# Block 0 of a retention and gating layer: the input scale folded into head 0's key, query and z weights, on 8 cores

**Profiler page.** The page is one execution under the profiler, slowest core; times in us unless marked ns, Lnnn a source line. Parts: engine busy times, 40 slices in busy tenths (PEclk is TensorE's granted clock), DMA queues, the critical chain, the costliest instruction groups (busy, mean ns, idle before and its releaser), DMA issues.

```text
span 822.1 us, 14784 instructions; the slowest of 8 cores (818.7 to 822.1 us)
## 1 busy us (share of the span) xinstructions
PE 772.1 (94%) x4555; PEld 424.8 (52%) x4640; DVE 440.6 (54%) x747; ACT 413.0 (50%) x891; POOL 324.8 (40%) x415
## 2 busy tenths in 40 slices
PE   0488999999999999999999999999999999999997
PEld 0345656775766666655544445544444444444443
DVE  2247767787877879754524659951111111111676
ACT  6487576778667776876536663321111111111444
POOL 5024425842763467056613366524243412211000
PEclk9999999999999999999999999999999999999999
DMA  8999572225214312751057041001334122210596
GB/s 222 171 228 180 93 118 49 40 41 102 40 28 86 70 27 47 123 103 26 16 103 180 1 69 35 1 26 41 89 78 103 60 42 51 52 52 1 185 300 231
DMA packets 50075, 72.11 MB, mean 88 GB/s; under 512 B 36560, under 2 KB 36688, under 8 KB 48592
## 3 DMA queue, kind: packets, MB, share of 16 engines
q0 software_dynamic: 5760, 29.62, 20.9%
q1 hardware_dynamic: 44096, 41.29, 18.9%
q10 hardware_dynamic: 144, 0.26, 0.1%
HBM read 84.00 MB, written 8.40 MB: 112 GB/s over the span
## 4 chain that ended last, share of the span: by engine, by line
PE 88%; DMA 6%; ACT 2%; issue 1%; DVE 1%; POOL 1%; SPq 0%; ACTq 0%; DVEq 0%; POOLq 0%
PE ps L357 60%; PE ps L527 10%; PE ps L668 7%; PE ps L570 7%; DMA sb_wm<-wm 4%; DMA sb_xs<-x 3%; PE ps L587 2%; PE ps L634 2%; PE ps L757 1%; PE ps L469 1%; ACT sb_junk L807 1%; PE ps L418 0%; DVE sb_xb L1137 0%; POOL sb_wm L1474 0%; DVE sb_rtmp L1190 0%
## 5 line engine op out<-in xcount | busy, mean ns | idle before, releaser
L1434 DVE TENSOR_TENSOR sb_sga<-ps,sb_sga 128x512 f32<-128x512 f32 x32 | 22.1, 692 | 178.0 <-ACT sb_sgb L1098 178.0
L357 PE MATMUL ps<-sb_hxT,sb_w4s 128*128 128x512 bf16 x502 | 115.0, 379 | 0.5
L1097 ACT ACTIVATE sb_sga<-ps 128x512 f32<-128x512 f32 x32 | 19.1, 597 | 179.2 <-PE ps L357 179.2
L1633 POOL TENSOR_TENSOR sb_mT<-sb_sga,sb_sgb 128x512 bf16<-128x512 f32 x32 | 40.4, 1262 | 158.1 <-DVE sb_sgb L1435 158.1
L527 PE MATMUL ps<-sb_hxT,sb_wh 128*128 128x512 bf16 x361 | 86.6, 379 | 0.8
L357 PEld LDWEIGHTS ps<-sb_hxT,sb_w4s 128*128 128x128 bf16 x512 | 50.0, 98 | 60.2
L1498 POOL TENSOR_TENSOR sb_qfb<-sb_q,sb_qdec 128x256 bf16<-128x256 bf16 x64 | 43.0, 672 | 79.0 <-DVE sb_kS L1228 57.9
L1484 POOL TENSOR_TENSOR sb_k<-sb_rtmp 128x512 bf16<-128x512 f32 x32 | 41.3, 1309 | 82.6 <-DVE sb_rtmp L1190 82.6
L570 PE MATMUL ps<-sb_hxT,sb_wh 128*128 128x512 bf16 x246 | 62.2, 379 | 0.5
L357 PE MATMUL ps<-sb_wh,sb_hxT 128*128 128x256 bf16 x512 | 61.6, 275 | 0.4
L357 PE MATMUL ps<-sb_yaT,sb_w4s 128*128 128x512 bf16 x251 | 59.9, 379 | 0.3
(11 more groups left out here) (164 smaller groups left out, 1427.3 us busy)
## 6 DMA issues: line engine op xcount, KB each, us to landing
sb_xs<-x SPq DMA_DIRECT2D x32, 512.0 KB, 7.8
sb_wh<-wh POOLq DMA_DIRECT2D x16, 512.0 KB, 9.5
sb_w4s<-w POOLq DMA_DIRECT2D x8, 1024.0 KB, 9.5
y<-sb_xs SPq DMA_DIRECT2D x15, 512.0 KB, 3.8
sb_wm<-wm POOLq DMA_DIRECT2D x12, 512.0 KB, 20.0
sb_wst<-wout SPq DMA_DIRECT2D x8, 512.0 KB, 7.0
sb_wU<-wB POOLq DMA_DIRECT2D x1, 2048.0 KB, 16.6
sb_wV<-wB POOLq DMA_DIRECT2D x1, 2048.0 KB, 15.4
```

The source lines that it names most:

```text
L357: last = pe.matmul(out, l, r, start=(i == 0), stop=(i == len(pairs) - 1))
L1633: pool.tensor_tensor(out=mT[:, dtile, tb * 512:(tb + 1) * 512], in0=sga[n % 2][:], in1=sgb[n % 2][:], op=ALU.add).then_inc(m_done.sem, 1)
```

**Timings so far.**

- time, median of 3: 823.47 us (822.31 to 975.31)
- the profiled execution's own time: 823.87 us
- its span, slowest core (all: 818.7 to 822.1): 822.1 us
- TensorE busy: 772.1 us (94%)
- VectorE, ScalarE, GpSimd busy: 440.6, 413.0, 324.8 us
- TensorE's share of the chain that ended last: 88%
- DMA's share of that chain: 6%

**Computes.**

```python
def reference(x, c, ctx, ...):            # x (8, 2048, 1024), ctx (8, 256, 1024)
    sh_x, sc_x, gt_x = split(silu(c) @ w_mod + b_mod, 3)       # per sample; the same of c_ctx for ctx
    hx = rms_norm(x, norm_g) * (1.0 + sc_x) + sh_x
    hc = rms_norm(ctx, norm_g) * (1.0 + sc_c) + sh_c
    kc, vc = heads(hc @ w_in[:, k]), heads(hc @ w_in[:, v])
    s_f, s_b = context_states(kc, vc)     # the start states of both directions
    q, k, v, z_a, u, v_g, z_b, g_a, g_b = split(hx @ w_in)     # 9 x 1024 columns, 4 heads of 256
    q, k = axial_rope(q / 16), axial_rope(k)
    ret = scan_forward(q, k, v, s_f) + scan_backward(q, k, v, s_b)   # chunks of 128
    y_a = group_norm(ret) * silu(z_a)
    y_b = spatial_gating(gelu(u), layer_norm(gelu(v_g))) * silu(z_b)
    merged = sigmoid(g_a) * (y_a @ w_proj_a) + sigmoid(g_b) * (y_b @ w_proj_b)
    return rms_norm(x + gt_x * (merged @ w_out))
```

**Change tried.** Head 0's k, q (blocks 0 and 1) and z (blocks 0 and 1) are multiplied from rows that are normalized but neither scaled nor shifted: xnT, which VectorE copies from the transposes. VectorE multiplies the weights by the scale instead (wkq, wz). The shift enters as a constant for each output column, which TensorE makes by multiplying the weights with the shift column (pe_bias); it is added in the rotation of k and q and in z's Silu. The pieces of w_mod are packed anew: the first 4 hold scale only, the next 4 shift only, in four buffers used twice, and z's weights are fetched between the two sets. ScalarE copies the twelve raw products from PSUM to SBUF. hxT of blocks 0 and 1, which v and all later stages use, is made from xnT when the shift is there. The z of blocks 0 and 1 goes to the start stage; the q of blocks 2 and 3 leaves it and becomes filler of head 0's backward sweep, with its rotation there too. Ten matmuls whose result is not used stand ahead of the first piece. The loads of x tiles 8 to 17 wait for piece 7 to land, not for the product of piece 5; two tiles share one root.

The diff, cut to its core:

```diff
-    wm = [m.take(f"wm{i}", [128, 2, 8, 128], BF16) for i in range(4, 8)]
-    m = Cursor(nc, tb_at)
-    wm = [m.take(f"wm{i}", [128, 2, 8, 128], BF16) for i in range(4)] + wm
+    raw = [m.take(f"raw{i}", [128, 2, 512], F32) for i in range(4)]
+    m = Cursor(nc, ring_at + 3 * 8192)
+    wkq = m.take("wkq", [128, 2, 8, 256], BF16)
+    wz = m.take("wz", [128, 8, 256], BF16)
+    xnT = Cursor(nc, tb_at).take("xnT", [128, 8, 1024], BF16)
...
+    raw_units = [(0, 0, "k"), (0, 0, "q"), (0, 1, "k"), (0, 1, "q")]
+    qk_order = raw_units + [(0, 2, "k"), (0, 3, "k"), (0, 2, "q"), (0, 3, "q")] + qk_units[8:]
+    rope_units = [(0, 0, "k"), (0, 1, "k"), (0, 0, "q"), (0, 2, "k"), (0, 1, "q"), (0, 3, "k"), (0, 2, "q"),
+                  (0, 3, "q")] + qk_units[8:]
     rope_halves = [u + (f,) for u in rope_units for f in range(2)]
 
-    hx_dve = {0: (0, 2, 4, 6), 2: (4, 5), 3: (0, 1, 4, 5), 4: (0, 1, 4, 5)}
+    hx_dve = {2: (0, 1, 4, 5), 3: (0, 1, 4, 5), 4: (0, 1, 4, 5)}
+    x_slot = list(range(8)) + [0, 1, 2, 3, 4, 8, 0, 1, 2, 3]
+    x_after = {8: 0, 9: 1, 10: 2, 11: 3, 12: 4, 13: 7, 14: 8, 15: 9, 16: 10, 17: 11}
...
+    def raw_bank(i):
+
+        return (0, 1, 2, 3, 4, 5, 6, 0, 1, 2, 3, 4)[i]
...
-    def pe_xtk(pe, kt):
-
-        if kt == 0:
+    def pe_xtk(pe, t):
+
+        if t == 0:
             pe.wait_ge(ident_set.sem, ident_set[0])
-        for t in range(8):
-            if kt == 0:
-                pe.wait_ge(xb_done.sem, xb_done[t])
-            last = pe.transpose(psb(6)[:, t * 128:(t + 1) * 128], xb[t][:, kt * 128:(kt + 1) * 128], ident[:])
+        pe.wait_ge(xb_done.sem, xb_done[t])
+        for kt in range(8):
+            last = pe.transpose(psb(t)[:, kt * 128:(kt + 1) * 128], xb[t][:, kt * 128:(kt + 1) * 128], ident[:])
         last.then_inc(xtk_done.sem, 1)
+
+    def pe_warm(pe):
+
+        pe.wait_ge(xn_done.sem, xn_done[5])
+        for i in range(10):
+            pe.matmul(ps[0][:], ident[:], xnT[:, 0, 0:512], start=True, stop=True)
...
-        src = hxd_done if kt in hx_dve[0] else hxa_done
-        pe.wait_ge(src.sem, src[0, kt])
-        if kt < 7:
-            pe_xtk(pe, kt + 1)
+        pe.wait_ge(ab_done.sem, ab_done["weights", kt // 2])
         for b, s in ((0, "k"), (0, "q"), (1, "k")):
             w = 1 if s == "k" else 0
-            if kt == 0 and b == 0:
...
-                last = pe.matmul(ps[pair_bank(0, b, s) + half][:], wh[:, w, kt, half * 128:(half + 1) * 128],
-                                 hxT[:, kt, b * 512:(b + 1) * 512], start=(kt == 0), stop=(kt == 7))
+                last = pe.matmul(ps[pair_bank(0, b, s) + half][:], wkq[:, w, kt, half * 128:(half + 1) * 128],
+                                 xnT[:, kt, b * 512:(b + 1) * 512], start=(kt == 0), stop=(kt == 7))
             if kt == 7:
                 last.then_inc(qk_mm.sem, 1)
-
-    def pe_pair0(pe, b, s):
-
-        bank = pair_bank(0, b, s)
-        w = 0 if s == "q" else 1
+        pe.matmul(ps[6][:], wkq[:, 0, kt, 0:128], xnT[:, kt, 512:1024], start=(kt == 0), stop=(kt == 7))
+
+    def pe_q1(pe):
+
+        pe.wait_ge(raw_out.sem, raw_out[0])
+        group(pe, ps[0][:], [(wkq[:, 0, kt, 128:256], xnT[:, kt, 512:1024]) for kt in range(8)]).then_inc(qk_mm.sem, 1)
+
+    def pe_zraw(pe, t):
+
+        dt, tb = divmod(t, 2)
+        if t == 0:
+            pe.wait_ge(ab_done.sem, ab_done["wz"])
+        pe.wait_ge(raw_out.sem, raw_out[t + 1])
+        group(pe, ps[t + 1][:], [(wz[:, kt, dt * 128:(dt + 1) * 128], xnT[:, kt, tb * 512:(tb + 1) * 512])
+                                 for kt in range(8)]).then_inc(z_mm.sem, 1)
+
+    def pe_bias(pe):
+
+        pe.wait_ge(ab_done.sem, ab_done["shift", 7])
+        for i in range(6):
+            w, half = (1, 0, 3)[i // 2], i % 2
+            last = group(pe, ps[7][:, 32 + i:33 + i],
+                         [(wh[:, w, kt, half * 128:(half + 1) * 128], bcb[:, kt:kt + 1]) for kt in range(8)])
+        last.then_inc(mod_mm.sem, 1)
+
+    def pe_k0(pe, b):
...
+    def pe_fill0(pe, n, i):
+
+        if i == 0:
+            if n == 0:
+                pe.wait_ge(rope_mul.sem, rope_mul[0, 3, "k", 1])
+            elif n in (2, 3):
+                pe.wait_ge(ctx_out.sem, ctx_out[0, n - 2])
+            elif n == 4:
+                pe.wait_ge(rope_mul.sem, rope_mul[0, 2, "q", 1])
+            elif n == 6:
+                pe.wait_ge(rope_mul.sem, rope_mul[0, 3, "q", 1])
+        if n < 4:
+            w, half, b = 0, n % 2, 2 + n // 2
+        else:
+            w, half, b = 3, n // 2 - 2, 2 + n % 2
+        for kt in range(4 * i, 4 * i + 4):
+            last = pe.matmul(ps[n % 4][:], wh[:, w, kt, half * 128:(half + 1) * 128], hxT[:, kt, b * 512:(b + 1) * 512],
+                             start=(kt == 0), stop=(kt == 7))
+        if i == 1 and n >= 4:
+            last.then_inc(z_mm.sem, 1)
+        elif i == 1 and half == 1:
+            last.then_inc(qk_mm.sem, 1)
...
-        pe_z(pe, h, 0, 0)
-        pe_z(pe, h, 0, 1)
+        fill = pe_z if h > 0 else lambda pe, h, n, i: pe_fill0(pe, n, i)
+        fill(pe, h, 0, 0)
+        fill(pe, h, 0, 1)
         pe_s0(pe, h, 1)
         pe_s0(pe, h, 0)
-        pe_z(pe, h, 1, 0)
-        pe_z(pe, h, 1, 1)
+        fill(pe, h, 1, 0)
+        fill(pe, h, 1, 1)
         for c in range(NT - 1, 0, -1):
             pe_kvb(pe, h, c)
             if c >= 4:
-                pe_z(pe, h, 2 + (NT - 1 - c) // 2, (NT - 1 - c) % 2)
+                fill(pe, h, 2 + (NT - 1 - c) // 2, (NT - 1 - c) % 2)
...
+        for t in range(8):
+            pe_xtk(pe, t)
+        pe_warm(pe)
         pe_mod(pe, 0)
-        pe_xtk(pe, 0)
-        for kt in range(8):
-            if kt < 7:
-                pe_mod(pe, kt + 1)
-            pe_first(pe, kt)
-        pe_pair0(pe, 1, "q")
+        pe_first(pe, 0)
+        for j in range(1, 4):
+            pe_mod(pe, j)
+            pe_first(pe, 2 * j - 1)
+            pe_first(pe, 2 * j)
+        pe_first(pe, 7)
+        pe_q1(pe)
+        pe_zraw(pe, 0)
+        pe_mod(pe, 4)
+        pe_zraw(pe, 1)
+        pe_mod(pe, 5)
+        pe_zraw(pe, 2)
+        pe_zraw(pe, 3)
+        pe_mod(pe, 6)
+        pe_mod(pe, 7)
+        pe_bias(pe)
         pe_v0(pe, 0)
-        pe_xtr(pe, 2, 0)
-        pe_v0(pe, 1)
-        pe_xtr(pe, 2, 1)
-        pe_pair0(pe, 2, "k")
-        pe_pair0(pe, 2, "q")
+        pe_v0(pe, 1, [0])
+        for t in range(8, 12):
+            pe_xtr(pe, t)
+        for t in range(8, 12):
+            pe_xtr(pe, t)
+        pe_v0(pe, 1, [1])
+        pe_k0(pe, 2)
         pe_v0(pe, 2, [0])
-        pe_xtr(pe, 3, 0)
-        pe_xtr(pe, 3, 1)
+        for t in range(12, 16):
+            pe_xtr(pe, t)
         pe_v0(pe, 2, [1])
-        pe_pair0(pe, 3, "k")
-        pe_pair0(pe, 3, "q")
+        pe_k0(pe, 3)
         pe_v0(pe, 3, [0])
-        pe_xtr(pe, 4, 0)
-        pe_xtr(pe, 4, 1)
+        for t in range(16, 18):
+            pe_xtr(pe, t)
         pe_v0(pe, 3, [1])
...
+    def act_raw(act, i):
+
+        if i < 8 and i % 2 == 0:
+            act.wait_ge(qk_mm.sem, qk_mm[raw_units[i // 2]])
+        elif i >= 8:
+            act.wait_ge(z_mm.sem, z_mm[0, i - 8])
+        dst = raw[raw_slot[raw_units[i // 2]]][:, i % 2, :] if i < 8 else zst[:, i - 8, :]
+        act.activation(out=dst, in_=ps[raw_bank(i)][:], func=AF.Copy).then_inc(raw_out.sem, 1)
...
+    def act_z0(act, zn):
+
+        if zn < 4:
+            dt, tb = divmod(zn, 2)
+            act.wait_ge(ab_done.sem, ab_done["bias"])
+            act.wait_ge(raw_out.sem, raw_out[8 + zn])
+            act.activation(out=yaT[:, dt, tb * 512:(tb + 1) * 512], in_=zst[:, zn, :], func=AF.Silu,
+                           bias=kqz[:, 4 + dt:5 + dt]).then_inc(z_out.sem, 1)
+        else:
+            dt, tb = zn // 2 - 2, 2 + zn % 2
+            act.wait_ge(z_mm.sem, z_mm[0, zn])
+            act.activation(out=yaT[:, dt, tb * 512:(tb + 1) * 512], in_=ps[zn % 4][:],
+                           func=AF.Silu).then_inc(z_out.sem, 1)
...
-    def dve_ab(dve, j):
+    def dve_xn(dve, t):
+
+        dve.wait_ge(xtk_done.sem, xtk_done[t])
+        dve.tensor_copy(out=xnT[:, :, t * 128:(t + 1) * 128],
+                        in_=psb(t)[:].rearrange("p (a b) -> p a b", a=8)).then_inc(xn_done.sem, 1)
+    def dve_scale(dve, j):
...
+        for kt in (2 * j, 2 * j + 1):
+            last = dve.scalar_tensor_tensor(out=acol[:, :, kt], in0=ps[7][:, 2 * kt:2 * kt + 2],
+                                            scalar=b1col[:, kt:kt + 1],
+                                            in1=colv[:, 24 + kt:25 + kt].broadcast_to([128, 2]), op0=ALU.add,
+                                            op1=ALU.mult)
+        last.then_inc(ab_done.sem, 1)
+        if j == 0:
+            dve.wait_ge(d_wh[1].sem, d_wh[1][0])
+            dve.wait_ge(d_wh[0].sem, d_wh[0][0])
+        dve.wait_ge(ab_done.sem, ab_done["scale", j])
+        for kt in (2 * j, 2 * j + 1):
```

(248 more changed lines are left out.)

80 lines of the change are left out of this document (36 added, 44 removed).

**Forecast.** From about 20 to 60 us TensorE was taken to be bound by the pieces of w_mod. The sum was 823.5 - 7 (start stage) + 3 (backward sweep) = 819.5 us; predicted 819 us, range 811 to 827.

**Outcome.** Slower: a run takes 3.2% more time than it did.

The changed kernel takes 849.39 us (848.31 to 850.33), the one before 822.89 us in the same comparison: a ratio of 1.0325, 95% interval 1.0305 to 1.0345. It is slower by 26.5 us. In some executions the cores of one die run at a lower granted clock and take longer (the kernel before once took 975.31 us); medians here count every execution, ratios and intervals leave these out. The profiled execution's own time is 850.33 us, the span of its slowest core 849.3 us, 27.2 us more than the 822.1 us of before. TensorE's mean granted clock on that core is 0.976 of full speed, against 0.997.

A forecast was written before the change was run, and what follows sets the result against it.

The forecast's parts named there:

- start stage: Up to the ctx products: 32 matmuls of q of blocks 2 and 3 leave it, taking 7 us off.
- fetches that move closer to their use: Gate pieces and head 1's weights, fetched closer to their use: 0 to 3 us, not in the sum.
- the rotations begin near 59 us: Start stage: rotations wait for the bias column and begin near 59 us, estimated for last piece and bias products.
- 32 us of work: VectorE in the start stage: 12 rotation halves 16.3 us, ten tile scalings, some 5 us of copies; about 32 us.
- The price of a rotation operation: VectorE's rotation halves in the start stage: two operations each, taken at 0.68 us per operation.
- Four rotation halves beside the recurrence: Backward sweep: four halves of 1.36 us on VectorE each delay the recurrence some 1.0 us, partly hidden; 3 us back.
- The strongest way to a slower kernel: Start stage gains nothing, sweep loses 4 us to stalls on late rotations and fetches: 827 us; no chance of its own.

**Why the prediction missed: one transpose shared the DMA engines with six weight fetches, and the start stage grew longer.**

The forecast was 819 us, 4 us faster, in a range of 811 to 827 us; measured were 849.39 us, 26.5 us slower. Two steps failed. The start stage, up to the first product of ctx, was to end 7 us earlier and ended 7.8 us later, a miss of 14.8 us. And fetches that move closer to their use, which the sum took at nothing, made TensorE stand still at the head of the first backward sweep: 17.1 us. The first was enough by itself: with the stall taken away and nothing else the kernel still took 833.09 us, above the range.

**The main cause.** The first backward sweep can't begin before the transposed copy (kn) of the rotated k of block 3 is in SBUF. In GpSimd's order the first two gate pieces of w_mod stood ahead of the rotation of that k; the change moved them behind it, because their buffers now hold the two ctx tiles. So all four gate pieces, and head 1's first weights behind them, are in flight while the transpose is. Before, the transpose was issued between two pairs of pieces and had the engines to itself: the DMA view of the kernel before, 94 to 98 us, shows this.

```profile
q1 hardware_dynamic: 1088, 0.26, 32.4%
q0 software_dynamic: 1, 0.00, 0.0%
...
sb_kn<-sb_k SPq DMA_TRANSPOSE x2, 2.5
```

In the kernel after, 104 to 130 us:

```profile
q0 software_dynamic: 863, 3.15, 83.7%
q1 hardware_dynamic: 1088, 0.26, 10.1%
...
sb_kn<-sb_k SPq DMA_TRANSPOSE x2, 20.6
```

With the pieces in flight the last half of it stands 25.24 us in the chain, and TensorE waits 16.9 us. With the pieces held back until the transpose had landed, the stall was gone and the kernel took 833.09 us (1.0101, 1.0070 to 1.0133) instead of 849.39 us; with only the order of the pieces and that k's rotation changed in the old kernel, it took 841.59 us instead of 824.81 us and waited 16.2 us at the same place. This is 17.1 of the 27.4 us by which the part up to the first forward step grew. The forecast had a term for this step, fetches that move closer to their use, at 0 to 3 us, and its sum took it at 0. That term failed, and it failed in kind as well: I looked for pieces that come too late for their own users, which none did, and not for a small transfer that they slow down.

**How the transpose is slowed.** It moves 0.26 MB in 1088 packets of 240 bytes, the fetches 3.15 MB in 863 packets of 3.65 KB (104 to 130 us). By engine, of 16, that is 68 packets of the one and 54 of the other, and the transpose ends only when the fetches do. In the middle of the wait, 118 to 120 us, the two go one for one:

```profile
q0 software_dynamic: 98, 0.39, 95.9%
q1 hardware_dynamic: 98, 0.02, 9.3%
```

Two fetches of head 1's weights that were issued 6 us after the transpose still delayed it, so it isn't a queue in order of issue. The Trainium skill, "DMA: Bandwidth & Descriptors", section "Queues, rings and completion order", says that each DMA engine goes round the queues that have work, a packet at a time. The trace agrees, with 98 and 98 packets in these 2 us. So this transfer, in small packets, got as many turns and hence hardly any of the bandwidth: 0.02 MB beside 0.39 MB. This doesn't account for the whole wait: from 111 to 113 us only 25 packets of both queues were handled, and why isn't shown.

**The start stage.** It was to end 7 us earlier, since the 32 matmuls of q of blocks 2 and 3 leave it; it ended 7.8 us later. The matmuls did leave: from the first product of k of block 2 to the first ctx product the kernel after needs 23.0 us, before it needed 25.4 us. But that is only 2.4 of the 7 us, because TensorE's busy time there fell by 6.1 us (from 23.8 to 17.7 us) and its idle time grew by 3.6 us (from 1.6 to 5.2 us), nearly all of it in waits for VectorE's tile scalings, which stand behind the rotations in VectorE's order. And the stretch began 10.3 us later (83.39 us, not 73.09 us). Two terms were too small there:

- The forecast let the rotations begin near 59 us; they began at 64.60 us, 5.6 us later, and before the change at 55.13 us. Every rotation now waits for the last shift piece (landed by 59.9 us; before, the product of the last piece ran at 51.92 us), for its two column steps and for 48 products of the shift with the weights. Releasing the first fetches earlier again, by x tile 2 and not 4, gave back 1.6 us of it; the rest, with z's weights ahead of the shift pieces as a likely part, was not taken apart.
- It gave VectorE 32 us of work behind that, without a pause; ctx was ready 40.9 us after the rotations began (105.5 us). Its busy time there is 34.8 us:

```profile
64.60:105.54 40.94, 34.82 (x46) 0.84 0.49 116
```

So 2.8 us of the 8.9 us are work and 6.1 us are waits, for which the forecast had no term; 2.6 us of these were for a root of ScalarE, the others for TensorE. Part of TensorE's time is the clock: the granted clock was 0.5 (1.2 GHz) from 76 to 84 us, behind a stretch (72 to 76 us) in which it had been busy 1.5 of 4 us, and there 16 products of v took 3.6 us, where 1.9 us is usual. With the 5.6 us above, the 8.9 us are 14.5 of the 14.8 us by which this stage missed its forecast.

The price of a rotation operation, 0.68 us, came from rows whose input lay in PSUM. The raw rows lie in SBUF, as does the cos and sin table, and in this form the operation and GpSimd's sum hold each other up, as the timeline of VectorE in the kernel after shows (start us, us):

```profile
65.93 0.75 DVE L1344 SCALAR_TENSOR_TENSOR sb_rtmp<-sb_raw,sb_kqz,sb_rope 128x512 f32<-128x512 f32 x1
66.59 1.76 DVE L1346 SCALAR_TENSOR_TENSOR sb_rtmp<-sb_raw,sb_kqz,sb_rope 128x512 f32<-128x512 f32 x1
68.27 0.74 DVE L1344 SCALAR_TENSOR_TENSOR sb_rtmp<-sb_raw,sb_kqz,sb_rope 128x512 f32<-128x512 f32 x1
68.94 1.76 DVE L1346 SCALAR_TENSOR_TENSOR sb_rtmp<-sb_raw,sb_kqz,sb_rope 128x512 f32<-128x512 f32 x1
```

GpSimd's timeline has its sums just there:

```profile
66.16 1.64 POOL L1650 TENSOR_TENSOR sb_k<-sb_rtmp 128x512 bf16<-128x512 f32 x1 [18.59 <-DVE sb_rtmp L1346]
68.49 1.65 POOL L1650 TENSOR_TENSOR sb_k<-sb_rtmp 128x512 bf16<-128x512 f32 x1 [0.69 <-DVE sb_rtmp L1346]
```

A sum starts at 66.16 us, the operation that VectorE begins at 66.59 us takes 1.76 us instead of 0.75 us, and the next pairs repeat it. Three of eight such operations were long; a fourth that began beside a sum (96.92 us) took 0.74 us, and there the two sums took 3.54 us. With the pieces held back and the sums cut to 32 columns, the rest written by a memset, the operation took 0.756 us on average, and the kernel 828.70 us, 1.0059 of before (1.0036 to 1.0083) instead of 1.0101 (1.0070 to 1.0133) with the pieces held back alone. The Trainium skill, "SBUF — State Buffer", section "Who interferes with whom", says that a VectorE instruction with two SBUF inputs contends with a GpSimd instruction that reads SBUF, and not with one that only writes it. The traces agree: 1.75 us beside a sum in three of four cases, 0.74 to 0.80 us beside memsets (0.62 us on average) and short sums.

**The backward sweep.** Four rotation halves beside the recurrence were to cost 3 us. With the pieces held back, the way from the first backward to the first forward step took 19.9 us against 18.3 us before: 1.6 us more at the full clock. TensorE waits there 0.6 us for a state update and 0.4 us for a rotation; that the halves cost all of the 1.6 us isn't shown. In the changed kernel it was 2.5 us, with the low clock at its head. The direction of this term was right, and its size about twice what was measured.

**The other side.** The strongest way to a slower kernel was put at 827 us: a start stage that gains nothing and a sweep that loses 4 us. The sweep's own loss was within that, the start stage was 7.8 us worse than nothing gained, and the stall of 17 us was not in it at all.

**What to carry to other kernels.**

Before fetches move to another place in the order, list every small transfer that an engine waits for and see what will be in flight beside it: a transpose in small packets that lands in 2.5 us alone took over 20 us beside large weight fetches, and one wait that held them back won 16 us. Price an operation from a row whose inputs lie in the same memory: f32 inputs that move from PSUM to SBUF can turn two engines that ran side by side into two that wait for each other. And work taken from TensorE shortens a stage only by as much as TensorE sets its length; here 7 us of matmuls left and 2.4 us were seen. Work that is added up for one engine is only a lower bound for a stage in which it waits for others: 32 us of forecast work took 40.9 us, 6.1 us of them waits.

**What the runs showed of the hardware that I had not expected.**

- Here a transfer's share of the DMA engines went by packets and not by bytes or order of issue: 1088 packets of 240 bytes, in two halves, landed in 2.5 us (median) alone and in 20.6 us beside 863 packets of 3.65 KB, two of whose transfers were issued after it; in 2 us of that wait 98 packets of each were handled.
- An f32 VectorE operation of 128x512 with both inputs in SBUF takes 0.75 us alone and, in three of four cases, 1.75 us when it begins beside a GpSimd sum of 128x512, which itself grows from 1.27 to 1.64 us.
- After 16.5 us without work TensorE's granted clock was 0.5 of full speed (1.2 GHz), and the first matmuls of 4 x 512 columns took 1.71 us, where 0.86 us is usual.
